# The expert sums stand four slots later in TensorE's program, the V gathers where they were

## The diff under test

One constant goes from 16 to 20. Each batch of sums stands four slots later in TensorE's program; since `FIN_SLOT` and `OUT_SLOT` are worked out from `SUM_AT`, the tile's finish on VectorE, its root on ScalarE and its store stand four slots later too. `FETCH_AT`, the rings, the turns of indices and weights, and `MOVE_SLOT` (59, where ScalarE overwrites the buffer that the store reads) stay. Of a grain's batches, number 5 now stands behind the turn of the next grain's weights, where it stood ahead of it.

```diff
@@ -2107,7 +2107,7 @@
 
         GELU_AT, WEIGHT_AT, TURN_W_AT, SPREAD_AT = 0, 3, 4, 6
         TURN_I_AT, IDXT_AT = 14, 20
-        FETCH_AT, SUM_AT = 13, 16
+        FETCH_AT, SUM_AT = 13, 20
         EXP_LAG = 20
         FIN_SLOT = SUM_AT + GRAIN - QUADS + 2
         MOVE_SLOT, BACK_SLOT, OUT_SLOT = 59, 10, FIN_SLOT + 6
```

## What the kernel has to compute

```python
def peer(xn, w_q, sub_keys, u, v):
    ...
        top, pos = lax.top_k(cand, PEER_TOPK)
        eidx = jnp.take_along_axis(cidx, pos, axis=-1)
        gate = jax.nn.softmax(top, axis=-1)
        act = jax.nn.gelu(jnp.einsum('thkd,td->thk', u[eidx], xc).astype(jnp.float32), approximate=False)
        return jnp.einsum('thk,thkd->td', (gate * act).astype(v.dtype), v[eidx])
```

## Baseline

| what | value |
|---|---|
| median of 3 runs | 4127.17 us (4124.54 to 4135.86) |
| profiled execution, its time and its span | 4139.02 us, 4137.2 us |
| busy: TensorE, VectorE, GpSimd, ScalarE | 70%, 62%, 51%, 20% |
| U gathers run | from 990.4 to 4056.3 us |
| V gathers run | from 1087.2 to 4118.6 us |
| V gather, issue to landing (min/median/max) | 5.6/11.1/20.2 us |
| U and V gathers' queue | 1086.75 of 1389.32 MB |

### Its profile

The page is one execution under the profiler, slowest core; times in us unless marked ns, Lnnn a source line. Parts: engine busy times, 40 slices in busy tenths (PEclk is TensorE's granted clock), DMA queues, the critical chain, the costliest instruction groups (busy, mean ns, idle before and its releaser), DMA issues.

```text
span 4137.2 us, 39864 instructions
## 1 busy us (share of the span) xinstructions
PE 2892.1 (70%) x13083; PEld 1543.3 (37%) x13083; DVE 2564.1 (62%) x5345; ACT 821.2 (20%) x1840; POOL 2105.7 (51%) x2147
## 2 busy tenths in 40 slices
PE   5999998797966977777768668446768673333334
PEld 4787786544433533332435224113433230000000
DVE  4552446425667876555888566578876666766752
ACT  3323113411122420111223101112330010000000
POOL 1000304001566655655766556677665667777775
PEclk8999999998987988888879889767888886566656
DMA  8414864536999999999999999999999999999998
GB/s 216 66 52 149 232 202 149 172 127 224 359 399 347 393 390 403 406 406 408 383 383 401 404 405 398 397 405 373 399 400 404 399 407 409 396 409 406 397 409 351
DMA packets 503868, 1389.32 MB, mean 336 GB/s; under 512 B 65864, under 2 KB 136496, under 8 KB 502640
## 3 DMA queue, kind: packets, MB, share of 16 engines
q0 software_dynamic: 298768, 1086.75, 68.3%
q1 hardware_dynamic: 204896, 300.02, 20.9%
HBM read 1330.10 MB, written 56.51 MB: 335 GB/s over the span
## 4 chain that ended last, share of the span: by engine, by line
DMA 31%; DVE 15%; POOL 10%; PE 10%; issue 10%; ACT 0%; DVEq 0%; ACTq 0%; POOLq 0%
DMA ring<-in_peer_u,idx 28%; DVE junkF L2425 6%; POOL ring L2249 5%; POOL ring L2242 5%; PE ps_l L1650 4%; DMA ring<-in_peer_v,idxT 3%; PE acc L2471 2%; PE ps_l L1719 1%; DVE nmax L1986 1%; PE ps_l L1849 1%; PE ps_l L1714 1%; DVE st L1972 1%; DMA gin<-zg_scr 0%; DVE e_f L2350 0%; DVE hit L2348 0%
## 5 line engine op out<-in xcount | busy, mean ns | idle before, releaser
L2425 DVE CUSTOM_DVE_ANT_0 junkF<-ring,ps_n2F 128x1024 bf16<-128x1024 f32 x1024 | 1249.4, 1220 | 830.8 <-DMA ring<-in_peer_u,idx 730.2
L2249 POOL DMA_INDIRECT ring<-in_peer_u,idx x1024 | 1002.3, 979 | 1064.2 <-DVE dots L2425 640.7
L2471 PE MATMUL acc<-ring,spread 128*32 128x512 f32 x4096 | 727.0, 845 | 924.9 <-DMA ring<-in_peer_v,idxT 924.7
L2242 POOL DMA_INDIRECT ring<-in_peer_v,idxT x1024 | 993.5, 970 | 328.7 <-issue 300.9
L1650 PE MATMUL ps_l<-lane 128*128 128x512 f32 x1856 | 837.0, 606 | 28.0 <-DMA lane<-n_scr 19.1
L2471 PEld LDWEIGHTS acc<-ring,spread 128*32 128x32 f32 x4096 | 145.9, 137 | 1386.5 <-issue 1383.7
L1650 PEld LDWEIGHTS ps_l<-lane 128*128 128x128 f32 x1856 | 351.7, 194 | 486.3 <-issue 477.4
L515 POOL DMA_DIRECT2D bias<-rpb_scr x16 | 13.2, 829 | 333.1 <-PE ps_dt L800 291.2
L1849 PE MATMUL ps_l<-lane 128*128 128x128 f32 (+1 forms) x832 | 136.4, 304 | 48.2 <-ACT lane L1891 48.2
L1897 ACT ACTIVATE st<-st,nmax 128x512 f32<-128x512 f32 x128 | 92.4, 722 | 327.7 <-DVE nmax L1986 327.6
L1849 PEld LDWEIGHTS ps_l<-lane 128*128 128x128 f32 (+1 forms) x832 | 110.2, 198 | 125.8 <-ACT lane L1891 104.7
(11 more groups left out here) (352 smaller groups left out, 4046.5 us busy)
## 6 DMA issues: line engine op xcount, KB each, us to landing
lane<-in_peer_wq SPq DMA_DIRECT2D x16, 2048.0 KB, 19.6
lane<-in_w_in SPq DMA_DIRECT2D x14, 2048.0 KB, 19.0
w_z<-in_w_in SPq DMA_DIRECT2D x16, 1024.0 KB, 6.0
adaB<-in_w_ada SPq DMA_DIRECT2D x16, 1024.0 KB, 6.4
lane<-in_w_na_br SPq DMA_DIRECT2D x8, 2048.0 KB, 33.5
lane<-in_w_ssd_br SPq DMA_DIRECT2D x8, 2048.0 KB, 20.2
lane<-in_w_out SPq DMA_DIRECT2D x8, 2048.0 KB, 19.8
ring<-in_peer_u,idx POOLq DMA_INDIRECT x1024
```

The lines of the kernel that those rows point to most:

```text
L2242: pool.indirect_dma_start(v_rows[:, nv % RV, :], None, a["peer_v"][0], bass.IndirectOffsetOnAxis(ap=idxT[:, m % 2, col:col + 1], axis=0)). ...
L2249: pool.indirect_dma_start(u_rows[:, n % RU, :], None, a["peer_u"][0], bass.IndirectOffsetOnAxis(ap=idx[:, i % RI, j:j + 1], axis=0)).then_ ...
L2425: nc.vector.tensor_tensor_reduce(out=junk[:, :], in0=u_rows[:, n % RU, :], in1=ps_n[:, :], scale=1.0, scalar=0.0, op0=ALU.mult, op1=ALU.ad ...
L2471: last = nc.tensor.matmul(acc[q * QUAD:(q + 1) * QUAD, cols], spread[:, m % 2, c0:c0 + QUAD], v_rows[:, nv % RV, cols], start=(g == 0 and ...
```

## Forecast, written ahead of the run

The prediction took gather bytes on the DMA engines as the bound: 0 us of bytes, at most 10 us lost to GpSimd's wait and at most 10 us won from earlier jobs cancel, giving 4127 us, range 4108 to 4147.

## On the chip

Slower: a run takes 1.5% more time than it did.

The kernel with the change took 4196.18 us (median of 8 runs, 4183.89 to 4207.03) against 4133.05 us before (median of 8): a ratio of 1.0153, 95% interval 1.0135 to 1.0172. It is slower by 63 us. The profiled executions have spans of 4137.2 and 4195.2 us, 58.0 us apart; the traces are compared on these.

What follows compares the result with a forecast made beforehand.

Steps and rivals of the forecast that it cites:

- the margin: GpSimd's V refill at slot 24, freeing sum moved from 16 to 20: still ahead, at most 10 us lost to waiting.
- The queue hides most of that: At GpSimd's V gathers: a queue some eight gathers deep hides most of the 26 us wait, even if it doubles.
- Bound by the bytes: From 1300 us on, gather bytes keep the DMA engines busy at 392 to 405 GB/s; the change removes 0 us.
- TensorE's wait for V rows: TensorE's 925 us of waiting should shrink or move behind jobs, but is not the bottleneck.
- The hoped-for 10 us from earlier jobs: TensorE's earlier jobs let the DMA rate rise from 392 towards 405 GB/s, winning at most 10 us.
- The later store: The tile's store comes 12 us later; ScalarE waits longer than its 31 us, with little behind it.
- The strongest way to slower: Where TensorE is full, late sums stop GpSimd's gathers: 1 us for some 35 more batches, 4162 us; slower by over 0.3%: 0.25.

## Afterwards

### Why the prediction was wrong

It forecast 4127 us, no change; measured were 4196.18 us, 1.5% more than the 4133.05 us of the kernel before.

**The main cause.** The change halves the distance between the sum that frees a V buffer and the gather that refills it, from eight slots to four. GpSimd's wait for the sums rose from 25.9 to 258.9 us, and since GpSimd issues U and V gathers in one order, the U gathers behind a waiting V gather came late as well; VectorE's wait for U rows rose from 713 to 806 us, and the last U gather started 58.1 us later, which is the difference of the spans, 58.0 us. Two runs show it: with the V gathers moved four slots later as well, and all else of the change kept, the kernel took 4134.28 us, the time of before; with the V gathers alone moved four slots earlier and nothing else touched, it took 4188.13 us. With the sums two slots later instead of four it took 4152.19 us.

**The step that failed: the margin.** The prediction saw that in a grain's cycle of 32 slots the gather that refills a V buffer stands at slot 24 and the sum that frees it moves from slot 16 to 20. It called the sum "still ahead of it", let a wait of 26 us double, and put the loss at 10 us at most. It counted the margin in slots of the program, as if all engines stood at the same slot. They do not. When a sum starts, GpSimd has issued U gathers 4.2 slots beyond VectorE's dots before the change (a mean over the first 176 of 256 batches, while TensorE has other jobs; its ring of U buffers is 5 deep), while TensorE keeps close to VectorE's slots: sums meant for slot 16 started with VectorE at 16.5 and GpSimd at 20.8. With the sums at 20, VectorE is at 18.7 and GpSimd already at 22.4: of four slots to the refill some 1.6 are left, some 5 us at 3 us a slot, and the sum itself takes 1.9 to 3.6 us of them. In 45% of the batches the V gather then starts within 0.5 us of the end of the sum, so GpSimd was standing there; before it was 3%.

**"The queue hides most of that."** The prediction meant that gathers already under way cover GpSimd's wait. Most of the 233 us more of waiting cost no time, but the rest was large. GpSimd's lines in the two pages, before and then after (busy us, mean ns, idle us ahead of them and what ended most of it):

```profile
L2249 POOL DMA_INDIRECT ring<-in_peer_u,idx x1024 | 1002.3, 979 | 1064.2 <-DVE dots L2425 640.7
...
L2242 POOL DMA_INDIRECT ring<-in_peer_v,idxT x1024 | 993.5, 970 | 328.7 <-issue 300.9
```

```profile
L2249 POOL DMA_INDIRECT ring<-in_peer_u,idx x1024 | 996.9, 974 | 898.2 <-DVE dots L2425 444.9
L2242 POOL DMA_INDIRECT ring<-in_peer_v,idxT x1024 | 996.1, 973 | 557.4 <-issue 283.4
```

The idle time ahead of V gathers rose by 228.7 us and that ahead of U gathers fell by 166.0 us, because GpSimd waited less for the dots that free U buffers (640.7 to 444.9 us): 62.7 us more in all, close to the 58 us by which the span grew. A quarter of the wait became time, and that quarter is more than the whole width of the range that the prediction gave (39 us).

**"Bound by the bytes."** The DMA engines did look full before, and near 390 to 405 GB/s the forecast saw no room to lose. The rate was not fixed: in the stretch from 1300 to 1700 us the busy share of the DMA engines went from 1.03 to 1.00 and the rate from 397 to 386 GB/s. TensorE's granted clock was 0.85 there in both traces, so the clock is not what cost this. Over the 2250 us from 1100 to 3350 us the rate was 396 GB/s before and 385 after, 2.8% less; an estimate from this is a loss of some 62 us. The prediction also said that the gathers wait for a freed V buffer. Before the change GpSimd waited far longer for the dots, 589 us against 26 us from 1100 us on. From 3700 us on, with no other job on TensorE, the rate stayed at 405 and 404 GB/s.

**TensorE's wait for V rows.** Right that it shrinks (924.7 to 661.6 us), and right that this is worth nothing by itself. The hoped-for 10 us from earlier jobs did not come: TensorE now waits for VectorE instead, 82 us for the grain's weights and 91 us for the read of `acc` (into which the sums go), where it had waited under 1 us for the weights. These two looked like causes, since the change puts the turn of the weights (matmuls that bring a grain's weights onto TensorE's partitions) ahead of a batch of sums that it stood behind, and moves the tile's finish, which reads `acc`, to a later slot. Their places are not the cause: putting the turn behind that batch again took its wait away and left the time at 4191.32 us, and with the V gathers alone moved earlier both waits appeared (85.5 and 70.0 us) with sums, finish and turns untouched. Whether the wait for the read of `acc`, which comes with the short distance, is itself part of the loss was not separated.

**The later store.** The prediction let ScalarE wait longer for it, at no cost. Right: the wait went from 30.7 to 36.1 us, and with the V gathers moved later too it was 37.1 us at the time of before.

**The strongest way to slower** that the prediction gave named the right mechanism (the sums late behind TensorE's jobs, GpSimd stopped for V buffers, the U gathers behind it), and was mis-sized: it took 35 more waits at 1 us of time each, 4162 us. There were 59 more (40 to 99), 2.6 us long on average (258.9 us over 99), and the kernel lost 63 us.

The Trainium skill's page Perfetto Trace Analysis (Identifying Performance Opportunities, Optimization Strategy) says that the same gap repeating for a stretch on an engine that should be saturated can mean that buffers ran out. The trace agrees: GpSimd's gap in front of the V gathers comes 99 times, 82 of them before 3400 us, where TensorE has other jobs, and it is the ring of 11 V buffers that is out. A larger ring was not tried.

What stays open is how much of TensorE's lateness comes from waits for VectorE that lie ahead of a stop, such as 23.68 us at one transpose. During GpSimd's stops themselves TensorE was at work for 236 of the 258.9 us, 143 us on sums and 93 us on other jobs, and idle for 23 us; what made it late before a stop no run separated.

### What to carry to other kernels

A ring's slack is the distance between the consumer that frees a buffer and the producer that refills it, measured where the engines really stand: subtract how far the producer's engine runs ahead before calling a margin safe. Here eight slots between sum and refill cost nothing, six cost 0.4% and four 1.4 to 1.5%, whichever end was moved (six was tried with the sums alone); so move consumer and producer together. A consumer's long wait for its data is no invitation to let it start later when the time at which it lets go of its buffer holds up an engine that feeds others in order.

### What the runs showed of the hardware

GpSimd itself is near its limit where TensorE has no other jobs: an indirect gather occupied it for 0.94 us and the next began 0.30 us later, so the two gathers of a slot take it 2.5 us. In that stretch a slot takes 2.61 us (from the starts of the U gathers of slots 800 to 1000), so GpSimd has some 0.1 us a slot there with which to make good a delay. Of the 61.1 us by which the U gather of slot 736 was late, 3.0 us were made good by slot 992. The DMA engines move 404 GB/s there, and no run separates the two limits.

GpSimd's timeline of the kernel after, in that stretch:

```profile
3463.79 0.94 POOL L2249 DMA_INDIRECT ring<-in_peer_u,idx  x1 [0.30 <-issue]
3465.04 0.94 POOL L2242 DMA_INDIRECT ring<-in_peer_v,idxT  x1 [0.30 <-issue]
3466.29 0.94 POOL L2249 DMA_INDIRECT ring<-in_peer_u,idx  x1 [0.30 <-issue]
```

Two starts of U gathers are 2.50 us apart, with no wait for any other engine between them.
